# A two-pass transformer layer with experts: casts of expert weights placed elsewhere, the second norm's transposes one tile later, modulation rows stored in one piece

### What is the reference?

```
def _layer(x, mod, lp, lambda_init, rope, ctx_k, ctx_v):
    shift1, scale1, gate1, shift2, scale2, gate2 = [mod[:, i] for i in range(ADA_CHUNKS)]
    h = _modulate(_rmsnorm(x, lp['norm1_g']), shift1, scale1)
    z = h @ lp['w_in']
    q, k, v, p, gl = jnp.split(z, ...)
    ...                                       # q and k normed, rotated on latent tokens
    o = _diff_attention(q, k_all, v_all, lam)
    o = _rmsnorm(o, lp['subln_g']) * (1.0 - lambda_init)
    attn_out = o.reshape(B, N, ATTN_W) @ lp['w_br_attn']
    pool_out = _pool_mixer(p, lp['pool_w'], lp['pool_scale']) @ lp['w_br_pool']
    g = jax.nn.sigmoid(gl + lp['b_gate']).reshape(B, N, N_BRANCHES, D_MODEL)
    merged = g[..., 0, :] * attn_out + g[..., 1, :] * pool_out
    x = x + gate1[:, None, :] * (merged @ lp['w_out'])
    h2 = _modulate(_rmsnorm(x, lp['norm2_g']), shift2, scale2)
    x = x + gate2[:, None, :] * _hier_moe(h2, lp)      # 16 SwiGLU experts, 2 for each token
    return x, k, v
```

### What does the change do?

The 42 casts are distributed otherwise. Before: pass 0 branches 7; pass 1 pooling 4, v 4, attention 24, branches 3 (the first three blocks). After: pass 0 branches 4 (the last four blocks), pass 0 `out_norm2` 4; pass 1 qk 8, pooling 3, attention 19, branches 4 (the last four blocks). Those in `out_norm2` and qk have no operation to wait for.

In `out_norm2` the product on GpSimd (`PM`), the modulated row on DVE (`HB`) and the transposes (`TR`) are separate, HB and TR are two tiles behind the matmuls of w_out, the router's matmuls three, and the loop has 11 steps instead of 10.

The four stores of 1,024 numbers with a stride (4 bytes each) become: the 32 columns are copied together, split into three bf16 parts, transposed and summed by three TensorE matmuls with the identity, copied to SBUF, and stored by one DMA of 32 rows of 512 bytes.

```diff
@@ out_norm2
+        def mid(s_):
+            if p == 0 and s_ in C_AT:
+                conv(*convs.pop(0), after=())
+
...
             rms_stat(t, 1)
-            S.tt('pool', PL[:, (t % 2) * 1024:(t % 2 + 1) * 1024], xs, xst[0][:], ALU.mult)
             S.dma('sp', y[p * 1024 + t * 128: p * 1024 + (t + 1) * 128, :], xs, ('x1o', t), kout=[('y', p, t)])
 
+        def PM(t):
+            S.tt('pool', PL[:, (t % 2) * 1024:(t % 2 + 1) * 1024], x1[:, t, :], xst[0][:], ALU.mult)
+
+        def HB(t):
+            S.stt(hb8[:, t, 0:1024], PL[:, (t % 2) * 1024:(t % 2 + 1) * 1024], rstd[:, t:t + 1], xst[1][:], ALU.mult, ALU.add)
+
         def TR(t):
-            S.stt(hb8[:, t, 0:1024], PL[:, (t % 2) * 1024:(t % 2 + 1) * 1024], rstd[:, t:t + 1], xst[1][:], ALU.mult, ALU.add)
...
-        for s_ in range(10):
+        for s_ in range(11):
+            if 0 <= s_ - 2 < 8:
+                HB(s_ - 2)
             if s_ < 8:
                 MM(s_)
...
-            if 0 <= s_ - 1 < 8:
-                TR(s_ - 1)
+            if 0 <= s_ - 2 < 8:
+                TR(s_ - 2)
+            if s_ < 8:
+                PM(s_)
+            mid(s_)
             if p == 1 and s_ == 8:
                 L_bf(2)
-            if 0 <= s_ - 2 < 8:
-                RT(s_ - 2)
-            if s_ == 5:
+            if 0 <= s_ - 3 < 8:
+                RT(s_ - 3)
+            if s_ == 6:
                 r0 = router(p, 0)
-            if 5 <= s_ <= 8:
+            if 6 <= s_ <= 9:
                 next(r0)
-            if s_ == 8:
+            if s_ == 9:
                 for _ in r0:
                     pass
@@ ada_fill, u == 9
-                        S.dma('sp', modrows[j, 0, :].rearrange("(c p) -> p c", p=128), a2T2[:, :, j], 'mro',
-                              slow=True, kout=[('modrows', j, 0)])
-                        S.dma('sp', modrows[j, 1, :].rearrange("(c p) -> p c", p=128), modT2[:, 24:32, j], 'mro',
-                              slow=True, kout=[('modrows', j, 1)])
+                    mod_rows()
+
+        def mod_rows():
+            m32, r32 = dmy[:, 0:32], dmy[:, 32:64]
+            m4 = m32.rearrange("p (j k c) -> p j k c", j=2, k=2)
+            S.cp('dve', m4[:, :, 0, :], a2T2[:].rearrange("p c j -> p j c"))
+            S.cp('dve', m4[:, :, 1, :], modT2[:, 24:32, :].rearrange("p c j -> p j c"))
+            parts = [vldm[:].bitcast(BF16)[:, 32 * i:32 * i + 32] for i in range(3)]
+            S.cp('dve', parts[0], m32)
+            S.tt('dve', r32, m32, parts[0], ALU.subtract)
+            S.cp('dve', parts[1], r32)
+            S.tt('dve', r32, r32, parts[1], ALU.subtract)
+            S.cp('dve', parts[2], r32)
+            for i in range(3):
+                S.mm(PS[4][0:32, 0:128], parts[i], ident[:], i == 0, i == 2)
+            S.cp('dve', lam_t[0:32, :], PS[4][0:32, 0:128])
+            S.dma('sp', modrows.rearrange("j k (c q) -> (j k c) q", q=128), lam_t[0:32, :], 'mro', kout=[('modrows', 0, 0)])
@@ qk_E3(n)
+            if p == 1 and n % 4 == 1:
+                conv(*convs.pop(0), after=())
@@ pl_M(g)
-            if p == 1:
+            if p == 1 and g in (0, 1, 2):
                 conv(*convs.pop(0), after=[ix])
@@ v tiles
-                if p == 1 and tile % 4 == 3:
-                    conv(*convs.pop(0), after=[ix])
@@ at_A(n)
-            if p == 1 and n % 8 == 2 and convs:
+            if n % 10 == 2 and (p == 1 or False):
                 conv(*convs.pop(0), after=[ix])
@@ branches
-        mrk = [('modrows', j, k) for j in range(2) for k in range(2)]
+        mrk = [('modrows', 0, 0)]
...
-                if convs and (2 * ng + blk < 7 or p == 1):
+                if 2 * ng + blk >= (4 if p == 0 else 4):
                     conv(*convs.pop(0), after=[ix])
@@ constants
+    C_AT = (1, 3, 5, 7)
```

### Where does the old version spend its time?

How to read it: one execution, slowest core, us unless ns; L and a number is a source line. 1 busy time by engine, 2 the same in 40 slices (tenths; PEclk the granted TensorE clock), 3 DMA queues, 4 the chain that set the end, 5 groups by cost and what they waited for, 6 DMA issues and landing times.

```text
span 1565.3 us, 24850 instructions; the slowest of 8 cores (1525.9 to 1565.3 us)
## 1 busy us (share of the span) xinstructions
PE 1081.1 (69%) x7791; PEld 594.3 (38%) x7791; DVE 615.0 (39%) x1403; ACT 618.5 (40%) x988; POOL 531.2 (34%) x445
## 2 busy tenths in 40 slices
PE   0398976875466358789998899007762769687895
PEld 0244444432122133344555554003321445454563
DVE  0255456311034456742323332001344535464564
ACT  1257576311022244437988872001221323233341
POOL 2046024532044567823213324001544212321342
PEclk9999886888676567989999999558875889999898
DMA  9969799999994795339999999999575898998862
GB/s 219 155 88 178 157 89 46 226 222 193 194 150 101 171 180 81 56 52 116 123 111 110 111 127 167 122 113 142 96 164 201 244 267 196 231 285 182 250 116 48
DMA packets 134490, 237.94 MB, mean 152 GB/s; under 512 B 16916, under 2 KB 76308, under 8 KB 133784
## 3 DMA queue, kind: packets, MB, share of 16 engines
q0 software_dynamic: 92224, 126.21, 61.9%
q1 hardware_dynamic: 31016, 65.37, 16.4%
q10 hardware_dynamic: 11056, 44.04, 8.6%
HBM read 273.17 MB, written 105.28 MB: 242 GB/s over the span
## 4 chain that ended last, share of the span: by engine, by line
PE 49%; DMA 12%; another core or an unknown queue 10%; issue 9%; DVE 9%; POOL 6%; ACT 3%; POOLq 1%; DVEq 0%; ACTq 0%; SPq 0%
PE psall L130 30%; PE psall L128 7%; DMA y<-screp,effi 7%; PE psall L1315 5%; PE psall L133 3%; DMA ring<-w_ada 3%; POOL ACC L153 3%; PE psall L1341 3%; DMA ring<-w_br_pool 2%; DVE PL L153 2%; DVE KR L163 1%; DVE PL L1347 1%; POOL PL L153 1%; DVE PL L163 1%
## 5 line engine op out<-in xcount | busy, mean ns | idle before, releaser
L150 ACT ACTIVATE PL<-psall 128x1024 bf16<-128x1024 f32 x224 | 211.8, 1057 | 24.8 <-PE psall L130 23.7
L130 PE MATMUL psall<-ring,hT 128*128 128x512 bf16 x768 | 186.1, 394 | 0.0
L128 PE MATMUL psall<-X,PL 128*128 128x129 bf16 x1792 | 154.4, 231 | 27.8 <-issue 13.6
L153 DVE TENSOR_TENSOR PL<-psall,PL 128x512 f32<-128x512 f32 x64 | 44.0, 691 | 281.4 <-PE psall L130 278.0
L150 ACT ACTIVATE PL<-psall,cpkb 128x512 bf16<-128x512 f32 x64 | 43.5, 687 | 271.3 <-PE psall L130 271.3
L130 PE MATMUL psall<-hT,ring 128*128 128x512 bf16 x640 | 149.8, 388 | 0.4 <-ACT ACC L173 0.4
L128 PEld LDWEIGHTS psall<-X,PL 128*128 128x128 bf16 x1792 | 110.5, 102 | 86.0 <-issue 83.8
L130 PE MATMUL psall<-mixT,ring 128*128 128x512 bf16 x128 | 35.4, 402 | 134.0 <-DMA ring<-w_br_pool 134.0
L1352 POOL DMA_INDIRECT y<-PL,effi x32 | 48.6, 1517 | 232.2 <-DVE xst L1347 108.9
L153 POOL TENSOR_TENSOR ACC<-PL 128x512 bf16<-128x512 f32 x32 | 40.3, 1263 | 245.4 <-DVE PL L153 245.3
L130 PEld LDWEIGHTS psall<-ring,hT 128*128 128x128 bf16 x768 | 75.0, 101 | 82.9 <-issue 18.5
(11 more groups left out here) (189 smaller groups left out, 1970.8 us busy)
## 6 DMA issues: line engine op xcount, KB each, us to landing
h2slot<-xst SPq DMA_DIRECT2D x16, 1040.0 KB, 35.0
X<-x SPq DMA_DIRECT2D x32, 512.0 KB, 11.0
ring<-w_in POOLq DMA_DIRECT2D x14, 1024.0 KB, 18.9
ewb<-ew_gate POOLq DMA_DIRECT2D x14, 1024.0 KB, 83.7
ewb<-ew_up POOLq DMA_DIRECT2D x14, 1024.0 KB, 83.5
ewb<-ew_down POOLq DMA_DIRECT2D x28, 512.0 KB, 83.6
ring<-w_ada POOLq DMA_DIRECT2D x12, 1024.0 KB, 39.1
ACC<-ewb ACTq DMA_DIRECT2D x5, 2048.0 KB, 24.4
```

What stands on the lines that cost most here:

```text
L128: return self.add('pe', lambda e: e.matmul(out, lhsT, rhs, start=start, stop=stop, skip_group_check=True), [lhsT, rhs], [out])
L130: return self.add('pe', lambda e: e.matmul(out, lhsT, rhs, start=start, stop=stop), [lhsT, rhs], [out])
L150: return self.add('act', lambda e: e.activation(out, in_, func, **kw), ins, outs)
L153: return self.add(eng, lambda e: e.tensor_tensor(out, in0, in1, op), [in0, in1], [out])
```

### How long did it take before?

| | |
|---|---|
| time, median of three runs | 1569.59 us |
| the profiled execution, its own time | 1567.05 us |
| span of its slowest core | 1565.3 us |
| spans of the eight cores | 1525.9 to 1565.3 us |
| granted TensorE clock, mean by core | 0.850 to 0.865 |
| busy share: TensorE, DVE, ACT, GpSimd | 69%, 39%, 40%, 34% |
| DMA queue q0 (GpSimd's), MB and share of 16 engines | 126.21 MB, 61.9% |
| DMA queue q1 (SyncE's), MB and share of 16 engines | 65.37 MB, 16.4% |
| DMA packets, of these under 512 B | 134,490, 16,916 |

### Did it help?

New time over old: 0.9101, so faster.

The changed kernel took 1423.26 us in the median of four runs (1419.51 to 1432.06); the kernel before took 1578.97 us beside it. The ratio is 0.9101, 95% interval 0.9017 to 0.9185: faster by 9%. In the profiled execution the slowest core had a span of 1422.7 us.

A forecast was written before the change was run, and what follows sets the result against it. The prediction took the kernel as bound by different things in turn, with the change acting where TensorE waits, mostly for weights. Its terms summed as 1569.6 - 45 - 68 - 34 + 26 = 1449 us; forecast 1450, range 1405 to 1500.

The forecast's parts named there:

- Branches, pass 1: Pass 1 branch stage: about thirteen fewer casts ahead of the last branch weights give back 68 of 83 us.
- Branches, pass 0: Pass 0 branch stage: three casts and the element-wise modulation stores gone from before the weight loads, about 45 of 58 us back.
- Second norm: Both second-norm stages: transposes two tiles behind find their rows ready, 34 of 39.7 us of TensorE wait saved.
- GpSimd in the qk stage: Pass 1 qk stage: eight casts, eleven issues of 0.7 us on busy GpSimd, cost 8 us.
- Loads of x in pass 1's norm: Load of x behind the casts issued in the pass 0 norm: slower, cost 5 us.
- First experts: Start of the experts: their weights come later because the stages before are shorter, cost 10 us.
- The new work for the modulation rows: Modulation rows: new TensorE and DVE work, cost 3 us.
- The strongest other way: Rival: branch-stage waits return at input weights, w_out or first experts; GpSimd's casts slow qk, third lag tile drains slowly: 1580 us.

### Why was the prediction right, and where its sizes were off?

It forecast 1450 us, in 1405 to 1500, and the kernel took 1423.26: 146 us below the 1569.59 from which it counted, where 120 were forecast. The direction and the mechanism held, and most terms were of the right order. The main cause of the outcome is the place of the expert casts in the one queue that they share with the layer's weights. With the casts placed anew and nothing else, the kernel took 1465.32 us, which is 7.1% saved of the 9.0% of the whole change, and the branch stage of pass 1 fell from 184.5 to 99.5 us on core 3. With eight of the casts moved from the qk stage back into attention, that stage was 161.1 us again and the kernel took 1469.00.

The sum had four gains, of 147 us together, and costs of 26. In the medians of the eight cores, the stages that gained fell by 181 us and the others grew by 38. Gains and costs were both forecast too small, so the error of the sum, 26 us, is smaller than that of the gains: that part is luck. Term by term, in medians of the eight cores where no core is named:

- **Branches, pass 1.** Forecast: 68 us back, since about thirteen fewer casts stand ahead of the last weights, with 15 left. Measured: 82.6 (85.1 on core 3), nothing left. Two parts of the placement are shown: eight casts issued early (with them back in attention the stage is 161.1 us on core 3) and none in the first four blocks (with the stage's own four casts put there it is 125.1).
- **Branches, pass 0.** Forecast: 45 us of 58. Measured: 53.3. Attributing the slow stretch at 211 to 283 us to the strided stores was right: with them replaced alone, that stretch carried 267 GB/s on core 3 instead of 69. The forecast took the stores and the casts as one term; in fact each alone removes most of the same wait (the stage is 110.9 us with the stores replaced alone and 114.6 with the casts moved alone, against 153.3), and putting the stores back into the changed kernel costs 18.9 us of the stage.
- **Second norm.** Forecast: 34 us of the 39.7 that TensorE waited for the modulated row, since two tiles behind the transposes would find it ready. Measured: 44.7 (26.2 and 18.5), but not from where it was forecast: the wait for the row fell by only 23.8 on core 3, to 15.9. The row is still not ready in time at 6 places, where it was not at 12 before. What made up for it stood in no term. The 7.3 us wait for w_out in pass 0 is gone; it stays, at 6 to 11 us, when the casts, the stores or the lag is changed alone, and goes when all three are changed. And the matmuls themselves took less time: on core 3 TensorE was busy 52.2 and 48.4 us before and 37.3 and 38.6 after, at a granted clock of 0.83 and 0.81 instead of 0.67 and 0.76. Core 3 exaggerates this; core 6 had a clock of 0.83 in pass 0 already before, and there the stage still fell from 80.7 to 60.2 us. With the two-tile lag alone the stages were 66.1 and 57.4 us.
- **GpSimd in the qk stage.** Forecast: 8 us for the issue of the eight casts. Measured: 3.0 (4.9 on core 3); when the casts are moved out of the stage it is 6.1 shorter again.
- **Loads of x in pass 1's norm.** Forecast: 5, for loads of x that stand behind the casts issued in the second norm. Measured: 13.6 (28.2 to 41.8), the term that was too small by the largest factor. On core 3 a 512 KB piece of x landed 37.3 us after issue instead of 8.3; on core 6 the Activation engine waits 15.2 us for x, in seven waits. The lag alone left the stretch at 28.6 us and the casts alone made it 36.9, so the casts issued in the second norm are the likely cause of the larger part; no run left out only those four.
- **First experts.** Forecast: 10, since their weights come later and the stages before them are shorter. Measured: 18.8 (12.0 on core 3). No part alone costs as much: the casts 3.3 us, the stored rows 5.5, the lag 1.5. Of the 18.8, 10 go away when the last four casts are issued one half-stage earlier. Those casts stand in the same queue ahead of the first experts' weights and the scatter of the rows.
- **The new work for the modulation rows.** Forecast: 3. The start of the branches moved by 1.4 us, which is within what the runs differ among themselves.
- **Not in the sum.** Attention in pass 1 has the same length (205.3 and 206.0 us); core 3 took 7.4 us longer for it, which is within what the cores of one execution differ (201.6 to 213.8 us).

The strongest other way, that the casts merely move their wait, was priced at 1580 us. It failed because the engines had idle time to fill: the DMA share in the qk stage of pass 1 was 0.54 (core 3, 567 to 677 us) and became 1.07, while the branch stage behind it kept its share (0.96) and lost its wait. A part did come back, as above: 19 us in the experts and 14 in the norm.

The gains do not add up. Alone, the casts save 7.1%, the stored rows 3.3% and the second norm 2.8%; together 9.0%. The largest overlap is the branch stage of pass 0, where the first two alone save 81 us and the whole change 53.3.

### What carries over to other kernels?

Where background transfers share a queue with transfers that are soon needed, look at the time from issue to landing of the needed ones: here 256 KB took 105 us before and 14 after, at a busy share of the engines of 0.95 and 0.96. Give each stage only as many background transfers as it can carry, start in the stages with room, and put none just ahead of a load that the current stage waits for. When a step is a chain of two engines, size the gain of a longer lag by the whole stage and not by the one wait: here the wait gave 24 us and the stages 45. And read a stage on all eight cores before taking a number from it: the differences read on core 3 alone were off by 4 to 9 us in four stages of ten, and the time of the slowest core can hide what a variant costs the others.

### What did the runs show of the hardware?

- **Four-byte stores take the engines from everyone.** The four strided stores together write 16 KB and landed 27 to 58 us after issue; SyncE was 0.4 to 16.2 us in issuing each. Meanwhile the DMA engines showed a share of 1.23 and the core moved 69 GB/s, against 267 with the stores replaced alone. The issues of the kernel before and of the changed kernel (columns: duration ns min/median/max, first and last start us):

```profile
L181 SPq DMA_DIRECT2D modrows<-a2T x2: 421/4924/9428, 209.0 to 211.2; - x2
L181 SPq DMA_DIRECT2D modrows<-modT x2: 1664/8913/16162, 209.4 to 220.7; - x2
```

```profile
L183 SPq DMA_DIRECT2D modrows<-lam_t x1: 325/325/325, 212.5 to 212.5; - x1
```

The Trainium skill, page "DMA: Bandwidth & Descriptors", section "Specifications", puts the smallest transfer at line rate at 512 B, which is the row length of the new store; the trace agrees as far as its two sizes go, since the store in rows of 512 B landed 5.9 us after issue. It adds what others pay. The fill of the expert slots, behind these stores in SyncE's queue, was issued from 236.9 to 349.8 us before and from 216.7 to 277.1 us after. GpSimd's queue pays too: 512 KB pieces of w_in, issued between 195 and 215 us, landed 51.6 us after issue before, 21.5 with the stores replaced alone and 35.7 in the changed kernel (core 3).

- **A stretch full of casts moves about 114 GB/s with the engines full.** Attention of pass 1 moved 114 GB/s with 19 casts, 114 with 24 and 113 with 27, at DMA shares of 1.04, 1.02 and 1.04. A cast counts here with the 1 MB that it writes in bf16; it reads twice that.

- **The granted clock followed the waits inside the stage.** In the branch stages of core 3 it was 0.82 and 0.78 with the waits for weights and 0.99 and 1.00 without: the first are stretches partly at 1.2 GHz, the second are at 2.4 GHz nearly throughout.
